# All attention projections of a two-layer decoder trunk in seven quarter-size products

## The chip, the cores and the metric

One core of one Trainium2 chip. The metric is the device time of one execution in microseconds (us), as the median of several executions.

## The reference

Two layers on 512 tokens of width 1024, all in float32. Each layer is a token mixer (layer 0 a convolution block, layer 1 gated linear attention, GLA), a cross-attention to 256 memory tokens, and a mixture of experts. XX

```python
for i in range(DEPTH):
    h = rms_norm(x, norm_mix[i])
    if i % 2 == 0: x = x + conformer_conv(h, ...)
    else:          x = x + gla_mixer(h, ...)           # ends in: ... silu(r)) @ gla_w_o
    x = x + mem_cross_attn(rms_norm(x, norm_xattn[i]), mem_n, ...)
    x = x + hier_moe(rms_norm(x, norm_ffn[i]), ...)

def mem_cross_attn(h, m, w_q, w_kv, w_o):              # 4 heads of 256
    q = (h @ w_q).reshape(B, S, XATTN_HEADS, XATTN_HD)
    k, v = ...(m @ w_kv)
    p = softmax(einsum('bshd,bmhd->bhsm', q, k) * XATTN_HD ** -0.5)
    return einsum('bhsm,bmhd->bshd', p, v).reshape(B, S, D_MODEL) @ w_o
```

## The kernel before

The residual xT and the normed hT are kept transposed, as 8 chunks of 128 features by 512 tokens, and each projection matrix comes as two tiles of 1024 x 512 in a ring of six weight slots. A tile is multiplied in one of two ways: as four chunks, each one output bank filled by eight products of 128x512; or, as `product` does it, by Winograd's form of Strassen's scheme, in seven products s = 1, 2, 6, 7, 5, 4, 3 of quarter size (a 512x256 block by a 512x256 block), where GpSimd makes sums of the weight blocks, VectorE sums of the input blocks (`x_sum`), and VectorE and ScalarE (`added`, `copied`) collect the results of two banks. Before the change one of the two tiles of `w_q`, of the cross-attention's `w_o` and of the GLA's `w_o` goes the second way, and the other goes the first way. In the cross-attention the four chunks of the second query tile lie between the scores, the transposed probabilities (`turn`) and the value products of the heads, so that TensorE has work while a softmax runs. After the output projection the tokens are turned for the experts (`turn_h`), the router's logits and the sums of squares of the norm are formed, VectorE finds each token's experts, and the expert stage begins.

Of the kernel before, what the change touches and what calls it, by code (L numbers as in the profile page):

```python
# [26 lines left out]
P = 128  # L27
D = 1024
T = 512
DEPTH = 2  # L30
# [46 lines left out]
HT_BANK = [2, 3, 2, 3, 4, 2, 3, 6]  # L77
# [17 lines left out]
ORDER = {2: [2, 3, 0, 1, 6, 7, 4, 5], 5: [0, 1, 2, 3, 6, 7, 4, 5], 3: [0, 1, 6, 7, 4, 5, 2, 3], 6: [0, 1, 6, 7, 4, 5, 2, 3]}  # L95
# [34 lines left out]
def build(nc, a, out):  # L130
# [18 lines left out]
    with ExitStack() as ctx:  # L149
# [210 lines left out]
        def place(i, c):  # L360
            return ORDER[i].index(c) if i in ORDER else c

        def wait_x(eng, i, c):

            if i in ORDER:
                u = {2: mixed_co[c // 4], 5: mixed_o, 3: mixed_xo[0], 6: mixed_xo[1]}[i]
                if c // 4 != u.i:
                    eng.wait_ge(*read({5: ("go", c), 3: ("xo", 0, c), 6: ("xo", 1, c)}[i]))
                else:
                    for j in ((2, 3) if c % 4 < 2 else (5, 4)):  # L370
                        eng.wait_ge(*read(("mix", u.no, j)))
# [55 lines left out]
        mixed_co = [Mixed(0, "conv_out", i, i, 0, (2 * i, 2 * i + 1), False) for i in range(2)]  # L427
        mixed_qk = [Mixed(1, "gla_in", i, 4 + i, 3, (2 * i, 2 * i + 1), False) for i in range(2)]
        mixed_v = [Mixed(1, "gla_v", i, 6 + i, 3, (2 * i, 2 * i + 1), True) for i in range(2)]
        mixed_r = [Mixed(1, "gla_r", i, 8 + i, 3, (0, 1), True) for i in range(2)]  # L430
        mixed_o = Mixed(1, "gla_o", 1, 10, 4, (6, 7), False)
        mixed_xq = [Mixed(l, "xq", 0, (2, 11)[l], (1, 5)[l], (4, 5), False) for l in range(DEPTH)]
        mixed_xo = [Mixed(l, "xo", 1, (3, 12)[l], (2, 6)[l], (5, 6), False) for l in range(DEPTH)]
        LAST_OF_SRC = [1, 2, 3, 9, 10, 11, 12]

        def quarter(u, cols, rows):

            tiled = slot_of(tile_no[(u.layer, u.kind, u.i)]).rearrange("p (k n) -> p k n", k=C)
            ks = slice(rows, C, 2) if u.kind == "gla_o" else slice(4 * rows, 4 * rows + 4)
            return tiled[:, ks, 256 * cols:256 * cols + 256]  # L440
# [10 lines left out]
        def x_quarter(x, rows, half):  # L451
            return x[:, 4 * rows:4 * rows + 4, 256 * half:256 * half + 256]
# [15 lines left out]
        def _(pe):  # L468
# [40 lines left out]
            def norm_sums(i):  # L509
                pe.wait_ge(norm_sum, i - 1)  # L510
                token_sums(("rs", i), [dg[:, :, :].rearrange("p t s -> p (t s)")])
# [21 lines left out]
            def product(u, s, x, wait=None):  # L533
# [8 lines left out]
                if s in (6, 7, 4):  # L542
# [4 lines left out]
                right = {1: lambda: x_quarter(x, 0, 0), 2: lambda: x_quarter(x, 1, 0), 6: lambda: x_sum(u.layer, 2),  # L547
                         7: lambda: x_sum(u.layer, 3), 5: lambda: x_sum(u.layer, 1), 4: lambda: x_sum(u.layer, 4),
                         3: lambda: x_quarter(x, 1, 1)}[s]()
                key = ("mix", u.no, s)  # L550
                b = take(key, u.banks[s in (2, 7, 4)])
                for a in range(2):
                    part = slice(a * P, (a + 1) * P)
                    for k in range(4):
                        if wait is not None and a == 0:
                            wait(k)
                        lhs, rhs = (right[:, k, part], left[:, k, :]) if u.by_token else (left[:, k, part], right[:, k, :])
# [3 lines left out]
                mm.then_inc(bank_full[b], 1)  # L561
# [29 lines left out]
            def attention(l):  # L591
                def scores(h):
                    if h < 2:
                        for j in ((2, 3), (5, 4))[h]:
                            pe.wait_ge(*read(("mix", mixed_xq[l].no, j)))
                    else:
                        for c in (2 * h, 2 * h + 1):
                            pe.wait_ge(*read(("q", l, c)))
                    for sp in range(2):
                        b = take(("s", l, h, sp))  # L600
# [7 lines left out]
                def turn(h):  # L608
                    pe.wait_ge(p_ready, 8 * l + 2 * h + 2)
                    for mc in range(2):  # L610
                        transposes(("pt", l, h, mc),
                                   [probs[:, (2 * h + t // 2) % 4, t % 2, mc * P:(mc + 1) * P] for t in range(TT)])

                def values(h):
                    for mc in range(2):
                        pe.wait_ge(*read(("pt", l, h, mc)))
                    for c in (2 * h, 2 * h + 1):
                        b = take(("o", l, c))
                        group(bank(b), lambda mc: vM[:, mc, c * P:(c + 1) * P],
                              lambda mc: pT[h % 2][mc], 2).then_inc(bank_full[b], 1)  # L620

                ni = 2 + 3 * l
                u = mixed_xq[l]
                wq = []

                def query(c):
                    if c == 4:
                        wq.append(tile(l, "xq", 1, ("q", l, 7)))
                    project_chunk(wq[0], c % 4, ("q", l, c), hT)

                product(u, 1, hT, lambda k: wait_h(pe, ni, k))
                product(u, 2, hT, lambda k: wait_h(pe, ni, 4 + k))
                product(u, 6, hT)
                product(u, 7, hT)
                pe.wait_ge(norm_sum, ni - 1)
                token_sums(("rs", ni), [dg[:, :, :].rearrange("p t s -> p (t s)")], 0)
                for j in (5, 4, 3):
                    product(u, j, hT)
                plan.next = 6
                query(4)  # L640
# [43 lines left out]
                return w  # L684

            def xo(l, w):
                ni = 3 + 3 * l

                order = ORDER[ni]

                def logits(c0):
                    if c0 == order[0]:
# [5 lines left out]
                    for c in (c0, c0 + 1):  # L698
                        o = SL * (c % 2)
                        mm = pe.matmul(PS[o:o + SL, LOGIT_BANK * BANK:(LOGIT_BANK + 1) * BANK], wr[:, c, :], hT[:, c, :],  # L700
                                       start=(c0 == order[0]), stop=(c0 == order[C - 2]))
                    if c0 == order[C - 2]:
# [34 lines left out]
                turn_h(3)  # L737
# [213 lines left out]
            xo(0, attention(0))  # L951
# [3 lines left out]
            def moe(l):  # L955
                b = take(("cs", l))
# [1452 lines left out]
```

## Time and profile before

| | |
|---|---|
| time, median of 3 runs | 1851.54 us (1851.01 to 1852.71) |
| the profiled execution, its own time | 1849.1 us |
| its span | 1847.4 us |
| TensorE (PE) busy | 1799.8 us, 97% |
| VectorE (DVE) busy | 713.6 us, 39% |
| ScalarE (ACT) busy | 383.4 us, 21% |
| GpSimd (POOL) busy | 293.4 us, 16% |
| share of the chain that ended last | PE 87%, DVE 10% |
| mean granted TensorE clock | 0.987 |

Times inside the profile are counted from the start of its span. A matrix product of 32-bit floats appears as two instructions, so a chunk of eight products is a row of x16, and a quarter-size product of 2 x 4 is also a row of x16. Products are pipelined, and the durations of neighbouring rows overlap a little: from start to start is the better measure.

### The profile page before, as it was taken

How to read it: one execution, taken by the hardware profiler on the slowest of the kernel's cores; microseconds unless marked ns; L12 is line 12 of the kernel's file. 1: busy time of each engine (PE TensorE's matmuls, PEld its weight loads, DVE VectorE, ACT ScalarE, POOL GpSimd, SP SyncE). 2: the span in 40 equal slices, each digit the busy share in tenths (PEclk: the TensorE clock that was granted, in tenths of full speed). 3: DMA queues.
4: the chain of work that ended last, by engine and by line, in shares of the span. 5: the costliest groups of instructions: out<-in, count | busy, mean ns of one | idle time of the engine just before them, and what ended most of it. 6: DMA issues, size and time to landing. Idle time of an engine off the chain costs nothing.

```text
span 1847.4 us, 20038 instructions
## 1 busy us (share of the span) xinstructions
PE 1799.8 (97%) x8084; PEld 1029.2 (56%) x8084; DVE 713.6 (39%) x1309; ACT 383.4 (21%) x678; POOL 293.4 (16%) x204
## 2 busy tenths in 40 slices
PE   8999999998999999999999999899999999999997
PEld 5445768566444444444477875765654444444444
DVE  3999153244223222222337422624322222322224
ACT  2433311212111111111135132122211111111112
POOL 0556335011000000000063420510200000000001
PEclk9999999998999999999999999999989999999998
DMA  9204141014999999999951211302189999999993
GB/s 363 99 29 174 64 144 66 29 66 183 374 416 419 420 420 419 420 418 420 415 185 46 91 46 53 130 1 95 65 349 419 414 422 420 421 417 421 420 420 149
DMA packets 90608, 477.64 MB, mean 259 GB/s; under 512 B 7758, under 2 KB 8188, under 8 KB 40972
## 3 DMA queue, kind: packets, MB, share of 16 engines
q1 hardware_dynamic: 89164, 470.88, 63.1%
q0 software_dynamic: 736, 3.15, 0.6%
q10 hardware_dynamic: 608, 2.24, 0.3%
q8 instruction: 67, 1.10, 0.2%
q14 instruction: 33, 0.27, 0.0%
HBM read 472.05 MB, written 4.19 MB: 258 GB/s over the span
## 4 chain that ended last, share of the span: by engine, by line
PE 87%; DVE 10%; ACT 1%; issue 1%; DMA 1%; POOL 0%; SPq 0%; POOLq 0%; DVEq 0%; ACTq 0%
PE PS L772 24%; PE PS L558 16%; PE PS L800 11%; PE PS L831 7%; PE PS L814 7%; PE PS L529 5%; DVE PS L2148 5%; PE PS L485 4%; PE PS L579 2%; PE PS L670 1%; PE PS L1097 1%; PE PS L568 1%; PE PS L821 1%; PE PS L786 1%; PE PS L843 1%
## 5 line engine op out<-in xcount | busy, mean ns | idle before, releaser
L1997 DVE TENSOR_TENSOR xT<-PS,xT 128x512 f32<-128x512 f32 x256 | 161.2, 684 | 239.9 <-PE PS L814 239.9
L772 PE MATMUL PS<-ring,xg 128*64 128x512 f32 x1024 | 226.8, 595 | 0.0
L772 PE MATMUL PS<-ring,hT 128*64 128x512 f32 x1024 | 226.3, 595 | 0.0
L800 PE MATMUL PS<-ring,hT 128*64 128x512 f32 x960 | 212.6, 595 | 0.0
L558 PE MATMUL PS<-ring 128*128 128x256 f32 x832 | 186.2, 383 | 5.5 <-DVE xT L1809 4.9
L558 PEld LDWEIGHTS PS<-ring 128*128 128x128 f32 x832 | 158.5, 192 | 31.2 <-issue 9.9
L529 PE MATMUL PS<-hT,ring 128*128 128x512 f32 x384 | 166.4, 592 | 0.7 <-DVE hT L2114 0.7
L772 PEld LDWEIGHTS PS<-ring,hT 128*64 128x64 f32 x1024 | 70.8, 137 | 135.4 <-issue 134.2
L772 PEld LDWEIGHTS PS<-ring,xg 128*64 128x64 f32 x1024 | 70.7, 137 | 135.0 <-issue 133.8
L800 PEld LDWEIGHTS PS<-ring,hT 128*64 128x64 f32 x960 | 66.3, 137 | 130.4 <-issue 129.4
L2025 DVE TENSOR_TENSOR ylo<-PS,yhi 128x1024 fp32r<-128x1024 f32 (+1 forms) x32 | 38.1, 1192 | 229.9 <-ACT yhi L1533 223.1
L529 PEld LDWEIGHTS PS<-hT,ring 128*128 128x128 f32 x384 | 72.6, 190 | 88.7 <-issue 87.7
L2148 DVE SCALAR_TENSOR_TENSOR PS<-RU,R,PS 128x512 f32<-128x512 f32 x168 | 111.3, 750 | 0.0
L1309 POOL TENSOR_TENSOR ring<-ring 128x1024 f32<-128x1024 f32 x13 | 30.6, 2356 | 506.4 <-PE PS L786 491.4
L814 PE MATMUL PS<-onehotT,yhi 128*128 128x512 f32 x256 | 108.6, 424 | 1.1 <-DVE xT L1997 1.1
L2019 DVE SCALAR_TENSOR_TENSOR hT<-hT,small,PS 128x512 f32<-128x512 f32 x32 | 23.9, 748 | 208.1 <-PE PS L772 208.1
L814 PE MATMUL PS<-onehotT,ylo 128*128 128x512 f32 x256 | 101.2, 395 | 0.0
L831 PE MATMUL PS<-onehot,hhi 128*128 128x256 f32 x512 | 89.2, 298 | 0.0
L831 PEld LDWEIGHTS PS<-onehot,hhi 128*128 128x128 f32 x512 | 71.4, 195 | 24.3 <-issue 24.3
L1527 ACT ACTIVATE hT<-PS 128x512 f32<-128x512 f32 x32 | 19.1, 597 | 314.9 <-PE PS L821 314.9
L831 PE MATMUL PS<-onehot,hlo 128*128 128x256 f32 x512 | 83.6, 287 | 0.0
L814 PEld LDWEIGHTS PS<-onehotT,yhi 128*128 128x128 f32 x256 | 48.1, 188 | 61.1 <-issue 50.3
(313 smaller groups left out, 2103.1 us busy)
## 6 DMA issues: line engine op xcount, KB each, us to landing
ring<-in_moe_w_gate SPq DMA_DIRECT2D x128, 1024.0 KB, 12.4
ring<-in_moe_w_up SPq DMA_DIRECT2D x128, 1024.0 KB, 13.8
ring<-in_moe_w_down SPq DMA_DIRECT2D x128, 1024.0 KB, 10.5
ring<-in_xa_w_kv SPq DMA_DIRECT2D x16, 1024.0 KB, 7.4
ring<-in_gla_w_in SPq DMA_DIRECT2D x12, 1024.0 KB, 9.4
ring<-in_conv_w_in SPq DMA_DIRECT2D x8, 1024.0 KB, 14.8
ring<-in_xa_w_q SPq DMA_DIRECT2D x8, 1024.0 KB, 6.2
ring<-in_xa_w_o SPq DMA_DIRECT2D x8, 1024.0 KB, 6.6
```

The lines of the kernel that those rows point to most:

```text
L485: mm = pe.matmul(o, lhs(k), rhs(k), start=(k == 0), stop=(k == nk - 1))
L529: mm = pe.matmul(bank(b), w[:, k * 512 + m * P:k * 512 + (m + 1) * P], src[:, k, :], start=(k == 0), stop=(k == C - 1))
L558: mm = pe.matmul(bank(b, 256 * a, 256 * a + 256), lhs, rhs, start=(s in (1, 2, 7) and a == 0 and k == 0), stop=(a == 1 and k == 3), skip_g ...
L579: mm = pe.matmul(bank(b, (m % 2) * NMEM, (m % 2 + 1) * NMEM), w[:, k * 512 + m * P:k * 512 + (m + 1) * P], memT[:, k, :], start=(k == 0), ...
L772: mm = pe.matmul(PS[e * SL:(e + 1) * SL, kind * BANK:(kind + 1) * BANK], x[:, k, (2 * (p % 2) + e) * SL:(2 * (p % 2) + e + 1) * SL], ring[ ...
L800: mm = pe.matmul(PS[e * SL:(e + 1) * SL, (2 + half) * BANK:(3 + half) * BANK], hidT[:, k, e * SL:(e + 1) * SL], ring[:, pair_slot(l, 4 + e ...
L814: mm = pe.matmul(bank(b), w[:, c * P:(c + 1) * P], onehotT[(p - 1) % 2][:, :], start=(w is yhi), stop=(w is ylo))
L831: mm = pe.matmul(bank(b, (c - c0) * 256, (c - c0 + 1) * 256), h[:, t, c * P:(c + 1) * P], onehot[:, q % 2, t, :], start=(h is hhi and t == 0),
L1309: pool.tensor_tensor(w_sum(u, 1), quarter(u, 1, 1), quarter(u, 1, 0), ALU.add).then_inc(w_mixed, 1)
L1997: dve.tensor_tensor(xT[:, c, :], bank(XBANK + b), xT[:, c, :], ALU.add).then_inc(g[f"x_read{b}"], 1)
L2025: dve.tensor_tensor(ylo[:, 0:n], PS[:, 2 * BANK:2 * BANK + n], yhi[:, 0:n].bitcast(F32), ALU.subtract).then_inc(g["ylo_done"], 1)
L2148: ins = dve.scalar_tensor_tensor(acc, src, w, acc, ALU.mult, ALU.add)
```

## The change

All five matrices now go through seven quarter-size products in both tiles. In the query projection the first tile's seven products come in one run, and the second tile's seven products lie between the scores, transposes and values of the heads; the heads are taken in the order 1, 0, 3, 2, and the scores of the last two stand side by side after the second tile is done. In the output projections product 1 of both tiles is formed early, between the last heads, product 2 of both follows, and then products 6, 7, 5, 4, 3 of the first tile and of the second. The x sums are made once and serve both tiles. Banks, the order of chunks and the order of work on the other engines follow from it. The order of a few DVE and ACT operations inside the GLA changes as well. The diff, cut to its core:

```diff
--- before.py
+++ after.py
...
-ORDER = {2: [2, 3, 0, 1, 6, 7, 4, 5], 5: [0, 1, 2, 3, 6, 7, 4, 5], 3: [0, 1, 6, 7, 4, 5, 2, 3], 6: [0, 1, 6, 7, 4, 5, 2, 3]}
+ORDER = [2, 3, 0, 1, 6, 7, 4, 5]
+HEAD_ORDER = [1, 0, 3, 2]
...
-        mixed_co = [Mixed(0, "conv_out", i, i, 0, (2 * i, 2 * i + 1), False) for i in range(2)]
-        mixed_qk = [Mixed(1, "gla_in", i, 4 + i, 3, (2 * i, 2 * i + 1), False) for i in range(2)]
-        mixed_v = [Mixed(1, "gla_v", i, 6 + i, 3, (2 * i, 2 * i + 1), True) for i in range(2)]
-        mixed_r = [Mixed(1, "gla_r", i, 8 + i, 3, (0, 1), True) for i in range(2)]
-        mixed_o = Mixed(1, "gla_o", 1, 10, 4, (6, 7), False)
-        mixed_xq = [Mixed(l, "xq", 0, (2, 11)[l], (1, 5)[l], (4, 5), False) for l in range(DEPTH)]
-        mixed_xo = [Mixed(l, "xo", 1, (3, 12)[l], (2, 6)[l], (5, 6), False) for l in range(DEPTH)]
-        LAST_OF_SRC = [1, 2, 3, 9, 10, 11, 12]
+        mixed_co = [Mixed(0, "conv_out", i, i, 0, ((6, 7), (2, 3))[i], False) for i in range(2)]
+        mixed_qk = [Mixed(1, "gla_in", i, 6 + i, 3, (2 * i, 2 * i + 1), False) for i in range(2)]
+        mixed_v = [Mixed(1, "gla_v", i, 8 + i, 3, (2 * i, 2 * i + 1), True) for i in range(2)]
+        mixed_r = [Mixed(1, "gla_r", i, 10 + i, 3, (0, 1), True) for i in range(2)]
+        mixed_o = [Mixed(1, "gla_o", i, 12 + i, 4, (4 * i, 4 * i + 1), False) for i in range(2)]
+        mixed_xq = [[Mixed(l, "xq", i, (2, 14)[l] + i, (1, 5)[l], ((0, 1), (5, 6))[i], False) for i in range(2)]
+                    for l in range(DEPTH)]
+        mixed_xo = [[Mixed(l, "xo", i, (4, 16)[l] + i, (2, 6)[l], ((7, 3), (5, 6))[i], False) for i in range(2)]
+                    for l in range(DEPTH)]
+        LAST_OF_SRC = [1, 3, 5, 11, 13, 15, 17]
...
@@ -645,51 +648,40 @@
                 else:
                     pe.wait_ge(s_back, 16)
                 scores(0)
-                query(5)
+                product(u1, 2, hT)
                 scores(1)
+                product(u1, 6, hT)
+                product(u1, 7, hT)
                 turn(0)
-                query(6)
+                product(u1, 5, hT)
+                turn(1)
                 values(0)
+                product(u1, 4, hT)
+                values(1)
+                product(u1, 3, hT)
                 scores(2)
-                turn(1)
-                query(7)
-                values(1)
                 scores(3)
+                for kind in MIXED:
+                    release[tile_no[(l, kind, l + 1)]] = ("mix", mixed_xo[l][1].no, 3)
+
+                def ready(k):
+                    pe.wait_ge(*read(("o", l, k)))
+
+                product(mixed_xo[l][0], 1, oT, ready)
                 turn(2)
-                plan.width = LOGIT_BANK
-                w = tile(l, "xo", 0, ("xo", l, 3))
-                release[tile_no[(l, "mix_x", l + 1)]] = ("mix", mixed_xo[l].no, 3)
-                release[tile_no[(l, "mix_w", l + 1)]] = ("mix", mixed_xo[l].no, 3)
-
-                def early(m, ks):
-                    if ks[0] == 0:
-                        take(("xo", l, m), LOGIT_BANK if m == 0 else None)
-                    b = plan.at[("xo", l, m)][0]
-                    for k in ks:
-                        pe.wait_ge(*read(("o", l, k)))
-                        mm = pe.matmul(bank(b), w[:, k * 512 + m * P:k * 512 + (m + 1) * P], oT[:, k, :],
-                                       start=(k == 0), stop=(k == C - 1))
-                    if ks[-1] == C - 1:
-                        mm.then_inc(bank_full[b], 1)
-
-                early(0, range(0, 4))
+                product(mixed_xo[l][1], 1, oT, None, (0,))
+                turn(3)
                 values(2)
-                turn(3)
-                early(1, range(0, 4))
                 values(3)
-                early(0, range(4, 6))
-                early(1, range(4, 6))
-                early(0, range(6, 8))
-                early(1, range(6, 8))
-                return w
-
-            def xo(l, w):
+                product(mixed_xo[l][1], 1, oT, None, (1,))
+                for i in range(2):
+                    product(mixed_xo[l][i], 2, oT, lambda k: ready(4 + k))
+
+            def xo(l):
                 ni = 3 + 3 * l
 
-                order = ORDER[ni]
...
-                u = mixed_xo[l]
-                product(u, 1, oT)
-                product(u, 2, oT)
+                for j in (6, 7, 5, 4, 3):
+                    product(mixed_xo[l][0], j, oT)
+                u = mixed_xo[l][1]
+                product(u, 6, oT)
+                turn_h(2)
+                product(u, 7, oT)
+                turn_h(3)
+                logits(2)
+                product(u, 5, oT)
                 turn_h(0)
-                product(u, 6, oT)
                 turn_h(1)
                 logits(0)
-                for j in (7, 5, 4, 3):
-                    product(u, j, oT)
-                project_chunk(w, 2, ("xo", l, 2), oT, b=0)
+                product(u, 4, oT)
+                product(u, 3, oT)
                 turn_h(6)
                 turn_h(7)
                 logits(6)
+                logits(4)
                 turn_h(4)
-                project_chunk(w, 3, ("xo", l, 3), oT, b=1)
-                turn_h(5)
-                logits(4)
-                logits(2)
-                turn_h(2)
-                plan.next = 4
-                norm_sums(ni)
-                b = take(("lt", l))
+                norm_sums(ni, 4)
+                b = take(("lt", l), 3)
                 pe.wait_ge(s_const, 2)
                 pe.wait_ge(lgT_ready, l + 1)
                 for t in range(TT):
                     mm = pe.matmul(bank(b, t * (NG + NE), (t + 1) * (NG + NE)), lgT[:, t * P:(t + 1) * P], fold,
                                    start=True, stop=True)
                 mm.then_inc(bank_full[b], 1)
-                turn_h(3)
+                turn_h(5)
...
@@ -1087,33 +1079,23 @@
             r_part(1, (3,))
             outputs(2)
             updates(3, range(0, 4))
-            w = tile(1, "gla_o", 0, ("go", 3))
-
-            def go_part(m, b, ks):
-                if ks[0] == 0:
-                    take(("go", m), b)
-                for k in ks:
-                    pe.wait_ge(*read(("gt", k)))
-                    mm = pe.matmul(bank(b), w[:, k * 512 + (m % 4) * P:k * 512 + (m % 4 + 1) * P], goT[k],
-                                   start=(k == 0), stop=(k == C - 1))
-                if ks[-1] == C - 1:
-                    mm.then_inc(bank_full[b], 1)
-
-            go_part(0, 0, range(0, 4))
+
+            def gated_chunk(k):
+                pe.wait_ge(*read(("gt", k)))
+
+            product(mixed_o[0], 1, goT, gated_chunk)
             updates(3, range(4, 7))
-            go_part(1, 1, range(0, 4))
             outputs(3)
             turned(2)
-            go_part(2, 4, range(0, 4))
-            go_part(3, 5, range(0, 4))
-            for m, b in enumerate((0, 1, 4, 5)):
-                go_part(m, b, range(4, 6))
+            product(mixed_o[1], 1, goT)
             turned(3)
-            for m, b in enumerate((0, 1, 4, 5)):
-                go_part(m, b, range(6, 8))
-            for j in (1, 2, 6, 7, 5, 4, 3):
-                product(mixed_o, j, qT)
-            xo(1, attention(1))
+            for i in range(2):
+                product(mixed_o[i], 2, goT, lambda k: gated_chunk(4 + k))
+            for i in range(2):
+                for j in (6, 7, 5, 4, 3):
+                    product(mixed_o[i], j, goT)
+            attention(1)
+            xo(1)
             moe(1)
 
             def turn_out(c, t):
...
-                    mix_first(mixed_xq[1])
-                    mix_last(mixed_o)
+                    mix_last(mixed_o[0])
+                    mix_last(mixed_o[1])
+                    mix_first(mixed_xq[1][0])
                 else:
                     mix_first(mixed_co[0])
                     mix_first(mixed_co[1])
                     mix_last(mixed_co[0])
-                    mix_first(mixed_xq[0])
+                    mix_first(mixed_xq[0][0])
                     mix_last(mixed_co[1])
                 norm_adds(2 + 3 * l)
-                mix_last(mixed_xq[l])
-                mix_first(mixed_xo[l])
-                pool.wait_ge(*full(("o", l, C - 1)))
+                mix_last(mixed_xq[l][0])
+                mix_first(mixed_xq[l][1])
+                mix_last(mixed_xq[l][1])
+                mix_first(mixed_xo[l][0])
+                mix_first(mixed_xo[l][1])
+                pool.wait_ge(*full(("o", l, 2 * HEAD_ORDER[HEADS - 1] + 1)))
                 groups, experts = slice(0, NG), slice(NG, NG + NE)
                 pool.memset(wr[:, :, NG + NE:], 0.0).then_inc(wr_pad, 1)
                 pool.dma_start(wr[:, :, groups], a["moe_w_grp"][l].rearrange("(k p) n -> p k n", p=P)).then_inc(s_wr, 16)
                 pool.dma_start(wr[:, :, experts], a["moe_w_exp"][l].rearrange("(k p) n -> p k n", p=P)).then_inc(s_wr, 16)
                 pool.dma_start(bt[:, groups], a["moe_b_grp"][l:l + 1, :].to_broadcast([P, NG])).then_inc(s_wr, 16)
                 pool.dma_start(bt[:, experts], a["moe_b_exp"][l:l + 1, :].to_broadcast([P, NE])).then_inc(s_wr, 16)
-                mix_last(mixed_xo[l])
+                mix_last(mixed_xo[l][0])
+                mix_last(mixed_xo[l][1])
                 norm_adds(3 + 3 * l)
...
                     dve.wait_ge(*full(("mix", LAST_OF_SRC[src - 1], 4)))
-                dve.tensor_tensor(x_sum(l, 1), x_quarter(x, 0, 1), x_quarter(x, 0, 0), ALU.subtract).then_inc(x_mixed, 1)
-
-            def mix_x_rest(src, l, x):
-
-                dve.wait_ge(x_mixed, 4 * src + 1)
-                dve.tensor_tensor(x_sum(l, 2), x_quarter(x, 1, 1), x_sum(l, 1), ALU.subtract).then_inc(x_mixed, 1)
-                dve.tensor_tensor(x_sum(l, 3), x_quarter(x, 1, 1), x_quarter(x, 0, 1), ALU.subtract).then_inc(x_mixed, 1)
-                dve.wait_ge(x_mixed, 4 * src + 2)
-                dve.tensor_tensor(x_sum(l, 4), x_quarter(x, 1, 0), x_sum(l, 2), ALU.subtract).then_inc(x_mixed, 1)
+                dve.tensor_tensor(like(x, x_sum(l, 1)), x_quarter(x, 0, 1), x_quarter(x, 0, 0), ALU.subtract).then_inc(x_mixed, 1)
+
+            def mix_x_rest(src, l, x, js=(2, 3, 4)):
+
+                for j in js:
+                    if j != 3:
+                        dve.wait_ge(x_mixed, 4 * src + j // 2)
+                    rows, half, less = {2: (1, 1, like(x, x_sum(l, 1))), 3: (1, 1, x_quarter(x, 0, 1)),
+                                        4: (1, 0, like(x, x_sum(l, 2)))}[j]
+                    dve.tensor_tensor(like(x, x_sum(l, j)), x_quarter(x, rows, half), less, ALU.subtract).then_inc(x_mixed, 1)
 
             def added(u, s, dst):
 
...
+                def normalise(n):
                     for sp in range(2):
-                        unit = 2 * h + sp
-                        dve.wait_ge(*read(("s", l, h, sp)))
+                        unit = 2 * n + sp
+                        dve.wait_ge(*read(("s", l, n, sp)))
                         cols = slice(2 * unit, 2 * unit + 2)
                         link(dve.reciprocal(srec[:, cols], ssum[:, cols]))
                         r = srec[:, cols].unsqueeze(2).to_broadcast([P, 2, NMEM])
                         dve.tensor_tensor(probs[:, unit % 4], probs[:, unit % 4], r, ALU.mult).then_inc(p_ready, 1)
 
-                def values(h):
+                def values(n):
+                    h = HEAD_ORDER[n]
                     for c in (2 * h, 2 * h + 1):
                         evacuate(("o", l, c), oT[:, c, :])
 
-                added(u, 5, qT)
-                added(u, 4, qT)
+                added(u0, 5, qT)
+                added(u0, 4, qT)
                 maxima(0)
                 normalise(0)
+                added(u1, 2, qT)
                 maxima(1)
                 normalise(1)
+                added(u1, 5, qT)
                 values(0)
+                added(u1, 4, qT)
+                values(1)
                 maxima(2)
                 normalise(2)
-                values(1)
                 maxima(3)
                 normalise(3)
+                o0, o1 = mixed_xo[l]
+                for c in range(4):
+                    dve.wait_ge(*read(("o", l, c)))
+                mix_x_first(o0.src, l, oT)
+                added(o0, 1, xT)
                 values(2)
                 values(3)
+                for c in range(4, C):
+                    dve.wait_ge(*read(("o", l, c)))
+                mix_x_rest(o0.src, l, oT, (2,))
+                added(o1, 1, xT)
+                added(o0, 2, xT)
+                mix_x_rest(o0.src, l, oT, (3, 4))
+                added(o1, 2, xT)
 
             def low(l, c):
                 dve.wait_ge(hhi_ready, C * l + place(3 + 3 * l, c) + 1)
...
@@ -2050,32 +2042,20 @@
                 for d, src in ((comb[:, 0, 6:P + 6], ident), (comb[:, 1, 6:P + 6], ident), (triR[:, :], tri),
                                (onesR[:, :], ones)):
                     link(dve.tensor_copy(d, src[:, :]))
-                u, ni = mixed_xo[l], 3 + 3 * l
-                for c in range(C):
-                    dve.wait_ge(*read(("o", l, c)))
-                mix_x_first(u.src, l, oT)
-                mix_x_rest(u.src, l, oT)
-                residual(("xo", l), ni, 0)
-                residual(("xo", l), ni, 1)
-                added(u, 1, xT)
-                added(u, 2, xT)
-                low(l, 0)
-                added(u, 6, xT)
-                low(l, 1)
-                added(u, 7, xT)
-                added(u, 5, xT)
-                added(u, 4, xT)
-                gained(ni, 6)
-                gained(ni, 7)
-                added(u, 3, xT)
-                gained(ni, 4)
-                gained(ni, 5)
-                residual(("xo", l), ni, 2)
+                ni = 3 + 3 * l
+                for u in mixed_xo[l]:
+                    for j in (6, 7, 5, 4):
+                        added(u, j, xT)
+                        if u.i == 1 and j in (7, 5):
+                            for c in ((2, 3) if j == 7 else (0, 1)):
+                                low(l, c)
+                    for c in (4 * u.i + 2, 4 * u.i + 3):
+                        gained(ni, c)
+                    added(u, 3, xT)
+                    for c in (4 * u.i, 4 * u.i + 1):
+                        gained(ni, c)
                 low(l, 6)
                 low(l, 7)
-                low(l, 4)
-                residual(("xo", l), ni, 3)
-                low(l, 5)
 
             dve.wait_ge(s_constp, NCONST)
             dve.memset(u[:, :, 0:KW - 1], 0.0).then_inc(s_const, 1)
...
@@ -2340,20 +2320,28 @@
             gated(2)
             states(3, range(4, 7))
             gated(3)
-            for c in range(C):
+            added(mixed_o[0], 1, xT)
+            for c in range(4):
                 dve.wait_ge(*read(("gt", c)))
-            mix_x_first(4, 1, qT)
-            mix_x_rest(4, 1, qT)
-            for c in range(4):
-                residual(("go",), 5, c)
-            for j in (1, 2, 6, 7, 5, 4):
-                added(mixed_o, j, xT)
-            gained(5, 6)
-            gained(5, 7)
-            mix_x_first(5, 1, hT)
-            added(mixed_o, 3, xT)
-            gained(5, 4)
-            gained(5, 5)
+            mix_x_first(4, 1, goT)
+            added(mixed_o[1], 1, xT)
+            for c in range(4, C):
+                dve.wait_ge(*read(("gt", c)))
+            mix_x_rest(4, 1, goT, (2,))
+            added(mixed_o[0], 2, xT)
+            mix_x_rest(4, 1, goT, (3, 4))
+            added(mixed_o[1], 2, xT)
+            for i in range(2):
+                for j in (6, 7, 5, 4):
+                    added(mixed_o[i], j, xT)
+                for c in (4 * i + 2, 4 * i + 3):
+                    gained(5, c)
+                if i == 1:
+                    dve.wait_ge(h_ready, 5 * C + 4)
+                    mix_x_first(5, 1, hT)
+                added(mixed_o[i], 3, xT)
+                for c in (4 * i, 4 * i + 1):
+                    gained(5, c)
             attention(1)
             xo(1)
             moe(1)
```

## Rows read from the trace of the kernel before

**Rows 1.** Timeline of PE in layer 0's cross-attention: start us, us, engine, line, operands, count

```profile
296.30 7.07 PE L558 MATMUL PS<-hT,ring 128*128 128x256 f32 x32
303.20 7.07 PE L558 MATMUL PS<-ring 128*128 128x256 f32 x32
...
321.36 7.03 PE L529 MATMUL PS<-hT,ring 128*128 128x512 f32 x16
328.23 3.62 PE L485 MATMUL PS<-RK,RU 128*128 128x256 f32 x16
```

**Rows 2.** Timeline of PE in layer 1's GLA output projection; in brackets idle time before

```profile
1159.03 7.07 PE L558 MATMUL PS<-RU,ring 128*128 128x256 f32 x32
1170.96 16.27 PE L558 MATMUL PS<-ring 128*128 128x256 f32 x64 [4.86 <-DVE xT L1809]
```

**Rows 3.** Timeline, all engines, of the end of layer 0's output projection

```profile
437.71 1.28 POOL L1294 TENSOR_TENSOR dg<-memT,dg 128x512 f32<-128x512 f32 x1 [7.87 <-ACT memT L1395]
...
439.14 1.00 PE L494 MATMUL PS<-ones,dg 128*128 128x1 f32 x8
```

More of the change, by code:

```diff
@@ L360, in place @@
         def place(i, c):
-            return ORDER[i].index(c) if i in ORDER else c
+            return ORDER.index(c) if i in (2, 3, 5, 6) else c
         def wait_x(eng, i, c):
[L365 to L371, printed above, removed]
+            if i in (2, 3, 5, 6):
+                u = {2: mixed_co, 5: mixed_o, 3: mixed_xo[0], 6: mixed_xo[1]}[i][c // 4]
+                for j in ((2, 3) if c % 4 < 2 else (5, 4)):
+                    eng.wait_ge(*read(("mix", u.no, j)))
             else:
@@ L451, in x_quarter, with x_chunk, like @@
         def x_quarter(x, rows, half):
-            return x[:, 4 * rows:4 * rows + 4, 256 * half:256 * half + 256]
+            cols = slice(256 * half, 256 * half + 256)
+            if x is goT:
+                return qT.rearrange("p (j h) t -> p h j t", j=2)[:, 2 * rows:2 * rows + 2, :, cols]
+            return x[:, 4 * rows:4 * rows + 4, cols]
+        def x_chunk(x, rows, half, k):
+            cols = slice(256 * half, 256 * half + 256)
+            return goT[4 * rows + k][:, cols] if x is goT else x[:, 4 * rows + k, cols]
+        def like(x, part):
+            return part.rearrange("p (h j) t -> p h j t", j=2) if x is goT else part
         def result(u, dst, s):
@@ L531, in project_chunk, with product @@
                 mm.then_inc(bank_full[b], 1)
-            def product(u, s, x, wait=None):
+            def product(u, s, x, wait=None, parts=(0, 1)):
                 n = tile_no[(u.layer, u.kind, u.i)]
@@ L546, in product @@
                         3: lambda: quarter(u, 0, 1)}[s]()
-                right = {1: lambda: x_quarter(x, 0, 0), 2: lambda: x_quarter(x, 1, 0), 6: lambda: x_sum(u.layer, 2),
-                         7: lambda: x_sum(u.layer, 3), 5: lambda: x_sum(u.layer, 1), 4: lambda: x_sum(u.layer, 4),
-                         3: lambda: x_quarter(x, 1, 1)}[s]()
+                right = {1: lambda k: x_chunk(x, 0, 0, k), 2: lambda k: x_chunk(x, 1, 0, k), 3: lambda k: x_chunk(x, 1, 1, k),
+                         6: lambda k: x_sum(u.layer, 2)[:, k, :], 7: lambda k: x_sum(u.layer, 3)[:, k, :],
+                         5: lambda k: x_sum(u.layer, 1)[:, k, :], 4: lambda k: x_sum(u.layer, 4)[:, k, :]}[s]
                 key = ("mix", u.no, s)
-                b = take(key, u.banks[s in (2, 7, 4)])
-                for a in range(2):
+                b = take(key, u.banks[s in (2, 7, 4)]) if 0 in parts else plan.at[key][0]
+                for a in parts:
                     part = slice(a * P, (a + 1) * P)
@@ L591, in attention, with scores @@
             def attention(l):
[L592 to L598, printed above, removed]
+                def scores(n):
+                    h = HEAD_ORDER[n]
+                    for j in ((2, 3), (5, 4))[h % 2]:
+                        pe.wait_ge(*read(("mix", mixed_xq[l][h // 2].no, j)))
                     for sp in range(2):
-                        b = take(("s", l, h, sp))
+                        b = take(("s", l, n, sp))
                         for st in range(2):
@@ L606, in scores, with turn @@
                         mm.then_inc(bank_full[b], 1)
-                def turn(h):
-                    pe.wait_ge(p_ready, 8 * l + 2 * h + 2)
+                def turn(n):
+                    pe.wait_ge(p_ready, 8 * l + 2 * n + 2)
                     for mc in range(2):
-                        transposes(("pt", l, h, mc),
-                                   [probs[:, (2 * h + t // 2) % 4, t % 2, mc * P:(mc + 1) * P] for t in range(TT)])
-                def values(h):
+                        transposes(("pt", l, n, mc),
+                                   [probs[:, (2 * n + t // 2) % 4, t % 2, mc * P:(mc + 1) * P] for t in range(TT)])
+                def values(n):
+                    h = HEAD_ORDER[n]
                     for mc in range(2):
-                        pe.wait_ge(*read(("pt", l, h, mc)))
+                        pe.wait_ge(*read(("pt", l, n, mc)))
                     for c in (2 * h, 2 * h + 1):
@@ L619, in values @@
                         group(bank(b), lambda mc: vM[:, mc, c * P:(c + 1) * P],
-                              lambda mc: pT[h % 2][mc], 2).then_inc(bank_full[b], 1)
+                              lambda mc: pT[n % 2][mc], 2).then_inc(bank_full[b], 1)
                 ni = 2 + 3 * l
[L623 to L636, printed above, removed]
+                u0, u1 = mixed_xq[l]
+                product(u0, 1, hT, lambda k: wait_h(pe, ni, k))
+                product(u0, 2, hT, lambda k: wait_h(pe, ni, 4 + k))
+                product(u0, 6, hT)
+                product(u0, 7, hT)
+                norm_sums(ni, 7)
                 for j in (5, 4, 3):
-                    product(u, j, hT)
-                plan.next = 6
-                query(4)
+                    product(u0, j, hT)
+                plan.width = 5
+                plan.next = 2
+                product(u1, 1, hT)
                 if l == 0:
@@ L700, in logits @@
                         mm = pe.matmul(PS[o:o + SL, LOGIT_BANK * BANK:(LOGIT_BANK + 1) * BANK], wr[:, c, :], hT[:, c, :],
-                                       start=(c0 == order[0]), stop=(c0 == order[C - 2]))
-                    if c0 == order[C - 2]:
+                                       start=(c0 == ORDER[0]), stop=(c0 == ORDER[C - 2]))
+                    if c0 == ORDER[C - 2]:
                         mm.then_inc(bank_full[LOGIT_BANK], 1)
@@ L950, in _ @@
                 product(mixed_co[1], j, sT)
-            xo(0, attention(0))
+            attention(0)
+            xo(0)
             branches = []
             def moe(l):
-                b = take(("cs", l))
+                b = take(("cs", l), 5)
                 for j in range(2):
@@ L1302, in mix_first @@
                     pool.wait_ge(ring_ld[n % RING][h], 16 * loads[n])
-                if u.no in (0, 1):
+                if u.layer == 0 and u.no < 2:
                     pool.wait_ge(*full(release[tile_no[(0, "mix_w", 0)] - RING]))
-                elif u.no in (4, 5):
+                elif u.kind == "gla_in":
                     pool.wait_ge(seg[0]["y_full"], YS)
@@ L1421, in attention, with softmax @@
             def attention(l):
-                def softmax(h):
-                    if h >= 2:
-                        act.wait_ge(*full(("pt", l, h - 2, 1)))
+                def softmax(n):
+                    if n >= 2:
+                        act.wait_ge(*full(("pt", l, n - 2, 1)))
                     for sp in range(2):
-                        unit = 2 * h + sp
+                        unit = 2 * n + sp
                         act.wait_ge(nm_ready, 8 * l + unit + 1)
-                        b = plan.at[("s", l, h, sp)][0]
+                        b = plan.at[("s", l, n, sp)][0]
                         for st in range(2):
@@ L1435, in softmax, with turn @@
                         ins.then_inc(bank_read[b], 1)
-                for c in ORDER[2 + 3 * l]:
+                for c in ORDER:
                     square(2 + 3 * l, c)
-                def query(c):
-                    evacuate(("q", l, c), qT[:, c, :])
-                def turn(h):
-                    if h >= 2:
-                        act.wait_ge(*full(("o", l, 2 * (h - 2) + 1)))
-                    for mc in range(2):
-                        evacuate(("pt", l, h, mc), pT[h % 2][mc])
-                u = mixed_xq[l]
-                copied(u, 1, qT)
-                copied(u, 6, qT)
-                copied(u, 7, qT)
+                def turn(n):
+                    if n >= 2:
+                        act.wait_ge(*full(("o", l, 2 * HEAD_ORDER[n - 2] + 1)))
+                    for mc in range(2):
+                        evacuate(("pt", l, n, mc), pT[n % 2][mc])
+                u0, u1 = mixed_xq[l]
+                copied(u0, 1, qT)
+                copied(u0, 6, qT)
+                copied(u0, 7, qT)
                 norm_root(2 + 3 * l)
-                copied(u, 3, qT)
-                query(4)
+                copied(u0, 3, qT)
+                copied(u1, 1, qT)
                 softmax(0)
-                query(5)
                 softmax(1)
+                copied(u1, 6, qT)
+                copied(u1, 7, qT)
                 turn(0)
-                query(6)
+                turn(1)
+                copied(u1, 3, qT)
                 softmax(2)
-                turn(1)
-                query(7)
                 softmax(3)
@@ L1477, in xo @@
                 act.activation(small[:, 150:151], ones[:, 0:1], ACT.Sqrt)
-                square(ni, 0)
-                square(ni, 1)
-                high(0)
-                high(1)
+                for c in (2, 3, 0, 1):
+                    square(ni, c)
+                for c in (2, 3, 0, 1):
+                    high(c)
                 for c in (6, 7, 4, 5):
@@ L1484, in xo @@
                 high(6)
-                square(ni, 2)
                 high(7)
-                high(4)
-                square(ni, 3)
-                high(5)
                 act.wait_ge(*full(("lg", l)))
@@ L1811, in attention @@
             def attention(l):
-                u, ni = mixed_xq[l], 2 + 3 * l
+                u0, u1 = mixed_xq[l]
+                ni = 2 + 3 * l
                 dve.wait_ge(h_ready, C * ni + C)
-                mix_x_rest(u.src, l, hT)
-                added(u, 2, qT)
+                mix_x_rest(u0.src, l, hT)
+                added(u0, 2, qT)
                 norm_recip(ni)
@@ L2260, in _ @@
             dve.wait_ge(q_scaled, C)
+            added(mixed_v[0], 5, vG)
             staged(0)
-            added(mixed_v[0], 5, vG)
+            added(mixed_v[0], 4, vG)
             staged(1)
-            added(mixed_v[0], 4, vG)
             staged(2)
             added(mixed_v[1], 2, vG)
-            staged(3)
             for j in range(2):
                 link(dve.memset(masked[j], 0.0))
-            for s in (5, 4):
-                added(mixed_v[1], s, vG)
+            added(mixed_v[1], 5, vG)
+            staged(3)
+            added(mixed_v[1], 4, vG)
             def mask(h):
```

48 lines of the change are left out of this document (22 added, 26 removed).

## The prediction

> TensorE bounds the kernel here: it is busy for 97% of the span, and in the attention its rows follow each other almost without idle time. So what counts is the work that it loses and the holes that open or close between its rows.
>
> Two quarter-size products take 6.90 us from start to start, so a tile of seven takes 24.2 us; a chunk takes 6.87 us, so a tile of four takes 27.5 us [rows 1]. Each converted tile saves 3.3 us. Five are converted, one in the GLA and two in each cross-attention: 16.5 us, all on the path.
>
> In the GLA's output projection TensorE waits 4.86 us for VectorE, which makes its four input sums only after the last gated chunk and adds the plain chunks before product 1 is collected; the four products behind the hole take 16.27 us instead of 13.8 [rows 2]. After the change product 1 of both tiles is collected before most sums are made, and product 2 of both tiles covers the first of the rest, so I expect this hole to close: 4.9 + 2.5 = 7.4 us.
>
> Against this stands the end of each output projection. The last thing finished there was one chunk, whose square reached the sum of the norm through one GpSimd add of 1.28 us, just ahead of the sums of squares on TensorE [rows 3]. Now the last product finishes two chunks, so a second add follows: about 1 us for each layer, 2 us together.
>
> The sum is 16.5 + 7.4 - 2 = 21.9 us, or 1829.6 us. The softmax of the last two heads has less work to hide under, and GpSimd's weight sums now run beside it; I put 1 us on that.
>
> The strongest way to the other side: these two heads, the sums and the wait for gated chunks each open holes of 4 to 5 us in both layers, behind which TensorE also runs slower, which eats the gain and ends at about 1856 us.
>
> I predict 1830.5 us, between 1825 and 1839; faster by over 0.2% 0.94, within 0.2% 0.03, slower 0.03.

## The result, and the profile after

The change acts on five 1024 x 1024 projections: `w_q` and `w_o` of the cross-attention in both layers, and `w_o` of the GLA.

| | before | after |
|---|---|---|
| time, median | 1851.28 us (1849.44 to 1852.71) | 1823.79 us (1822.85 to 1826.32) |
| ratio, 95% interval | | 0.9854 (0.9837 to 0.9871) |
| span of the profiled execution | 1847.4 us | 1821.0 us |

The kernel became 27.5 us faster by the medians; 21 us were forecast, and the time lies 1.2 us under the range. The first part of the page after, busy time, share of the span and instructions:

```profile
span 1821.0 us, 20642 instructions
## 1 busy us (share of the span) xinstructions
PE 1782.4 (98%) x8324; PEld 1073.9 (59%) x8324; DVE 738.4 (41%) x1324; ACT 382.7 (21%) x678; POOL 341.8 (19%) x224
```

TensorE's busy time fell by 17.4 us, from 1799.8, and the span by 26.4 us: about a third of the gain is waiting that went away, not busy time. Where it went is seen by cutting both timelines at the same pieces of work, by the starts of PE's rows (us):

| from ... to | before | after | difference |
|---|---|---|---|
| start ... last values product of the memory | 227.70 | 230.04 | +2.3 |
| ... first query product, layer 0 (convolution's output projection) | 68.60 | 63.16 | -5.4 |
| ... first gather of the experts, layer 0 (attention) | 155.55 | 148.14 | -7.4 |
| ... first product of layer 1 (experts) | 483.34 | 484.44 | +1.1 |
| ... first query product, layer 1 (GLA) | 255.33 | 245.88 | -9.4 |
| ... first gather of the experts, layer 1 (attention) | 155.45 | 148.31 | -7.1 |
| ... end | 501.43 | 501.03 | -0.4 |

The 2.3 us at the start come from one weight tile, for which TensorE waited 3.28 us instead of 2.23, and from the 64 products behind it, which took 15.59 us instead of 14.05. The change does not touch this stretch, and over all seven profiled runs this wait lies between 2.2 and 3.5 us. The stretch of the convolution's output projection, which was converted in both kernels and is not in the forecast, became 5.4 us shorter.

The lines after the change stand against those of before. The two query tiles up to the first scores of layer 0 (timeline of PE), for [rows 1]:

```profile
293.20 7.07 PE L569 MATMUL PS<-hT,ring 128*128 128x256 f32 x32
300.11 7.07 PE L569 MATMUL PS<-ring 128*128 128x256 f32 x32
...
314.82 7.07 PE L569 MATMUL PS<-hT,ring 128*128 128x256 f32 x32
321.72 3.62 PE L496 MATMUL PS<-RK,RU 128*128 128x256 f32 x16
```

A pair of products still takes 6.91 us, and after the second tile's product 1 the scores begin at once. From 293.20 to the end of the row at 429.08 PE shows no idle time at all: the softmax of the last two heads found enough work to hide under.

The GLA's output projection, for [rows 2], without a hole, and 13.82 us to the row that follows it:

```profile
1130.22 7.07 PE L569 MATMUL PS<-RU,ring 128*128 128x256 f32 x32
1137.12 13.98 PE L569 MATMUL PS<-ring 128*128 128x256 f32 x64
1150.94 3.62 PE L569 MATMUL PS<-RU,ring 128*128 128x256 f32 x16
```

The end of layer 0's output projection, for [rows 3], with two adds behind the last product and a wait for them; in layer 1 it is the same:

```profile
427.73 2.75 POOL L1276 TENSOR_TENSOR dg<-memT,dg 128x512 f32<-128x512 f32 x2 [0.71 <-ACT memT L1383]
...
430.58 1.05 PE L505 MATMUL PS<-ones,dg 128*128 128x1 f32 x8 [0.84 <-POOLq L1278]
431.49 1.06 PE L725 MATMUL PS<-small,lgT 128*128 128x36 f32 x8
```

And the list of whom PE waited for (us in total, times, longest), first before, then after:

```profile
PE PS L960 <- DVE hlo L1861: 13.7, 2, 6.9
...
PE PS L558 <- DVE xT L1809: 4.9, 1, 4.9
PE PS L558 <- ACT hT L1386: 3.8, 1, 3.8
```

```profile
PE PS L952 <- DVE hotR L1879: 9.0, 4, 3.8
...
PE PS L505 <- POOLq L1278: 1.7, 2, 0.8
PE PS L1037 <- issue: 1.7, 1, 1.7
...
PE PS L569 <- DVE xT L1784: 0.8, 1, 0.8
```

Three waits of before are gone or shorter: for VectorE's `hlo` ahead of the expert counts (line 960 before; at line 952 after it is `hotR` that is waited for), for VectorE's `xT` in the GLA, and for ScalarE ahead of the convolution's output projection, where 0.8 us for VectorE's `xT` are left. Two are new: the sum of the norm, and 1.65 us in the GLA (L1037). The profile puts the latter down to "issue"; but in the kernel these products wait for the last of VectorE's state updates, whose row starts at 1118.53 for 1.51 us and so ends at 1120.04, and L1037 starts at 1120.15.

### The profile page after: what moved, and what is told of

The parts are those of the page before. It is cut to its first block, busy times and chain, and to the rows that moved or that the text cites. A ratio compares the mean times of both kernels' runs of the same rounds, so it can differ in the third digit from the quotient of the medians.

```text
span 1821.0 us, 20642 instructions
## 1 busy us (share of the span) xinstructions
PE 1782.4 (98%) x8324; PEld 1073.9 (59%) x8324; DVE 738.4 (41%) x1324; ACT 382.7 (21%) x678; POOL 341.8 (19%) x224
## 4 chain that ended last, share of the span: by engine, by line
PE 87%; DVE 10%; issue 1%; ACT 1%; DMA 1%; POOL 0%; POOLq 0%; SPq 0%; DVEq 0%; ACTq 0%
PE PS L763 25%; PE PS L569 22%; PE PS L791 12%; PE PS L822 7%; PE PS L805 7%; DVE PS L2128 5%; PE PS L496 5%; PE PS L591 2%; PE PS L812 1%; PE PS L580 1%; PE PS L777 1%; PE PS L540 1%; PE PS L834 1%; DMA ring<-in_xa_w_kv 1%; DVE PS L2126 1%
## 5 line engine op out<-in xcount | busy, mean ns | idle before, releaser
L569 PE MATMUL PS<-ring 128*128 128x256 f32 x1152 | 257.1, 382 | 4.4 <-DVE RC L1784 2.9
L569 PEld LDWEIGHTS PS<-ring 128*128 128x128 f32 x1152 | 218.5, 191 | 40.9 <-issue 11.7
L1291 POOL TENSOR_TENSOR ring<-ring 128x1024 f32<-128x1024 f32 x18 | 42.7, 2374 | 580.0 <-PE PS L777 490.5
L540 PE MATMUL PS<-hT,ring 128*128 128x512 f32 x256 | 110.1, 592 | 0.7 <-DVE hT L2094 0.7
L540 PEld LDWEIGHTS PS<-hT,ring 128*128 128x128 f32 x256 | 48.6, 190 | 61.7 <-issue 60.9
```

The source lines that it names most:

```text
L569: mm = pe.matmul(bank(b, 256 * a, 256 * a + 256), lhs, rhs, start=(s in (1, 2, 7) and a == 0 and k == 0), stop=(a == 1 and k == 3), skip_g ...
L1291: pool.tensor_tensor(w_sum(u, 1), quarter(u, 1, 1), quarter(u, 1, 0), ALU.add).then_inc(w_mixed, 1)
```

## The experiments

The forecast had nothing for the convolution's projection and a loss ahead of the experts, where the trace shows gains. The theory is that two choices of output banks that came with the change, and GpSimd's new order in the GLA, each close or shorten a hole (idle time of TensorE between two products) by themselves, and that the converted tiles give the rest. The rival is that the conversion and the new order of products close these holes.

### e1: only the banks of the convolution's output projection

```diff
-        mixed_co = [Mixed(0, "conv_out", i, i, 0, (2 * i, 2 * i + 1), False) for i in range(2)]
+        mixed_co = [Mixed(0, "conv_out", i, i, 0, ((6, 7), (2, 3))[i], False) for i in range(2)]
```

> The kernel before, with only the banks of the convolution's output projection changed, from 0 and 1 for its first tile to 6 and 7 (second tile still 2 and 3). Theory: in the kernel before, TensorE idles 3.77 us ahead of that projection because bank 0 and 1 are emptied late by ScalarE, and the first two products behind the hole take 9.66 us instead of 6.9; on banks 6 and 7 nobody is late, so both disappear and about 0.8 us of waiting remains: 3.8 + 2.7 - 0.8 = 5.5 us faster, about 1845.8 us. Rival: the hole closed in the changed kernel because the work ahead of it ran 2.3 us later there, and the banks have no part in it: hole still 3 to 4 us, time within 1 us of the kernel before.

Measured: 1846.48 us against 1851.23, ratio 0.9971 (0.9961 to 0.9982). The timeline of the kernel before (ACT and PE), and then that of this run (PE):

```profile
240.59 4.04 ACT L1612 ACTIVATE RU<-RC,vecT 128x512 f32<-128x512 f32 x6 [2.03 <-DVE RC L2171]
...
244.53 1.06 ACT L1386 ACTIVATE hT<-PS 128x512 f32<-128x512 f32 x2
...
245.36 9.66 PE L558 MATMUL PS<-RU,ring 128*128 128x256 f32 x32 [3.77 <-ACT hT L1386]
```

```profile
244.21 7.07 PE L558 MATMUL PS<-RU,ring 128*128 128x256 f32 x32
252.13 4.12 PE L558 MATMUL PS<-ring 128*128 128x256 f32 x18 [0.85 <-DVE xT L1809]
```

ScalarE empties the banks of the memory's values (L1386) only behind six activations; the projection's first product wants one of these banks. On banks 6 and 7 it starts at once, although nothing was converted here. The theory holds. This trace alone does not exclude the rival, as the last values product started 2.8 us later here too (230.47 against 227.70). But with the banks of this projection left as they were it started at 230.89 in the run of e2 and at 230.50 in that of e5, and the hole was there, 3.80 and 3.82 us long. So the rival falls.

### e2: only the bank of the expert counts

```diff
-                b = take(("cs", l))
+                b = take(("cs", l), 5)
+                plan.next = 7
```

(The second line keeps the banks of what comes later as they were.)

> The kernel before, with only the bank of the table of expert counts changed, in both layers, from 6 to 5. Theory: in the kernel before the counts wait for VectorE to split the last turned chunk, which lies in bank 6 too; on bank 5 they begin once the one-hot of the first choice is done, as in the changed kernel: from the logit fold to the first gather of the expert stage 9.85 us instead of 11.85, 2.0 us per layer, less what a slower TensorE takes back, 3 to 4 us faster in all, about 1847.8 us. Rival: the shorter way from the fold to the gather comes from the other order of the turned chunks, and the bank alone does nothing: 11.85 us as before, time within 1 us.

Measured: 1847.54 us against 1851.23, ratio 0.9979 (0.9969 to 0.9988). PE at the end of layer 0's attention, before and then in this run: the logit fold (L734), the counts (L960, L961) and the first gather (L831).

```profile
440.00 1.06 PE L734 MATMUL PS<-small,lgT 128*128 128x36 f32 x8
...
448.42 0.47 PE L960 MATMUL PS<-hotR,triR 128*128 128x128 f32 x1 [6.89 <-DVE hlo L1861]
...
451.85 1.20 PE L831 MATMUL PS<-onehot,hhi 128*128 128x256 f32 x4
```

```profile
443.46 1.06 PE L734 MATMUL PS<-small,lgT 128*128 128x36 f32 x8
...
448.90 0.44 PE L961 MATMUL PS<-hotR,triR 128*128 128x128 f32 x1 [3.91 <-DVE hotR L1888]
...
450.83 0.47 PE L961 MATMUL PS<-hotR,triR 128*128 128x128 f32 x1 [0.92 <-DVE hotR L1888]
...
453.41 1.20 PE L831 MATMUL PS<-onehot,hhi 128*128 128x256 f32 x4
```

From the fold to the gather 9.95 us instead of 11.85, 1.9 us for this layer and as much for the other (9.84 against 11.74): the counts of the first choice now run while VectorE still looks for the second. The theory holds.

### e3: only GpSimd's order in the GLA

```diff
-                    mix_first(mixed_xq[1])
                     mix_last(mixed_o)
+                    mix_first(mixed_xq[1])
```

> The kernel before, with only GpSimd's order changed in layer 1: the first three weight sums of the query projection come after the last sum of the GLA's output projection, not ahead of it. Theory: the hole of 4.86 us in that projection comes from VectorE's input sums, which take 3.3 us each while GpSimd makes weight sums and 1.2 us alone; without GpSimd beside them all four take 1.2 us, VectorE collects product 1 about 6 us earlier, the hole closes and the four products behind it take 13.8 instead of 16.3 us: 7.2 us faster, about 1844.1 us. Rival: VectorE's order of work is the cause (it collects the four plain chunks ahead of product 1), and GpSimd only a small part: the hole shrinks by less than 2 us and at least 3 us of it stay.

Measured: 1844.30 us against 1851.23, ratio 0.9959 (0.9944 to 0.9973). GpSimd and VectorE before, then VectorE and PE in this run:

```profile
1152.63 2.36 POOL L1309 TENSOR_TENSOR ring<-ring 128x1024 f32<-128x1024 f32 x1
1152.82 3.26 DVE L1792 TENSOR_TENSOR ring<-RU 128x1024 f32<-128x1024 f32 x1 [13.50 <-ACT RU L1386]
1155.07 3.21 POOL L1311 TENSOR_TENSOR ring<-ring 128x1024 f32<-128x1024 f32 x1
1156.12 3.25 DVE L1797 TENSOR_TENSOR ring<-RU,ring 128x1024 f32<-128x1024 f32 x1
...
1162.58 1.21 DVE L1800 TENSOR_TENSOR ring<-RU,ring 128x1024 f32<-128x1024 f32 x1
...
1170.14 1.47 DVE L1809 TENSOR_TENSOR xT<-PS,xT 128x512 f32<-128x512 f32 x2
```

```profile
1156.01 1.23 DVE L1792 TENSOR_TENSOR ring<-RU 128x1024 f32<-128x1024 f32 x1 [13.50 <-ACT RU L1386]
1157.27 1.23 DVE L1797 TENSOR_TENSOR ring<-RU,ring 128x1024 f32<-128x1024 f32 x1
...
1162.23 7.07 PE L558 MATMUL PS<-RU,ring 128*128 128x256 f32 x32
...
1169.13 13.98 PE L558 MATMUL PS<-ring 128*128 128x256 f32 x64
```

The hole of 4.86 us and the slow products behind it [rows 2] are gone although VectorE still collects the plain chunks ahead of product 1. So with VectorE's order as it was, GpSimd's work beside VectorE opened the hole; the rival, by which GpSimd is only a small part, falls. Whether VectorE's order alone would close the hole too was not tried. By an estimate from the rows of before it would: the last sum ends at 1163.79, TensorE is busy with products 1 and 2 until 1166.10, and the collection of product 1 (L1809, 0.7 us) waits until 1170.14 only because the plain chunks lie between.

### e4: the three edits together, no tile converted

The edits of e1, e2 and e3 in one kernel.

> The kernel before with these three edits together and no tile converted. Theory: they add up, 5.5 + 3.5 + 7.2 = 16.2 us faster, about 1835 us, and the conversion of the five tiles itself is then worth what is left to the changed kernel, about 11 us: 16.5 us less 1.65 us of a new wait in the GLA, 1.7 us of a later sum of squares and some slower rows behind the router. Rival: the five tiles are worth their full 16.5 us and more, and the three edits only about 10 us, because a hole that is closed reappears further on: about 1841 us.

Measured: 1836.16 us against 1851.23, ratio 0.9915 (0.9898 to 0.9932), 15.1 us by the medians. Alone they gave 4.8, 3.7 and 6.9, together 15.4: they add up. To the changed kernel 1836.16 - 1823.79 = 12.4 us remain for the conversion with its new order of work and its new waits. Of the two numbers expected here, 1835 and 1841, the first was met to 1.2 us.

### e5: the two bank choices undone in the changed kernel

```diff
-HT_BANK = [0, 1, 2, 0, 1, 2, 0, 1]
+HT_BANK = [0, 1, 2, 0, 1, 2, 0, 5]
...
-        mixed_co = [Mixed(0, "conv_out", i, i, 0, ((6, 7), (2, 3))[i], False) for i in range(2)]
+        mixed_co = [Mixed(0, "conv_out", i, i, 0, (2 * i, 2 * i + 1), False) for i in range(2)]
```

> The changed kernel with two bank choices undone: the first tile of the convolution's output projection back on banks 0 and 1, and in both layers the table of expert counts in the same bank as the last turned chunk (bank 5 for both). All tiles stay converted. Theory: in the kernel before, the first edit alone took 4.8 to 5.4 us off and the second 3.7 to 3.9 us, by medians and intervals; if they are worth the same in the changed kernel, undoing them costs 8.5 to 9.3 us, so about 1832.7 us, with a hole of 3 to 4 us ahead of the convolution's output projection and about 2 us more from the logit fold to the first gather, per layer. Rival: in the changed kernel the other order of work hides these waits anyway, and the extra gain comes from converted tiles that are worth more than 3.3 us each: less than 2 us slower, under 1826 us.

Measured: 1832.80 us (1829.70 to 1833.63), 9.0 us above the changed kernel's 1823.79. The kernel before took 1850.53 us beside it, a ratio of 0.9895 (0.9875 to 0.9915); by that comparison the loss is 9.8 us, as the gain fell from 27.5 to 17.7 us. Both waits are back (waits of PE):

```profile
PE PS L952 <- DVE hlo L1853: 12.7, 2, 6.3
...
PE PS L569 <- ACT hT L1374: 3.8, 1, 3.8
```

From the logit fold to the first gather of layer 0 now pass 12.01 us, where the changed kernel has 9.85. The theory holds in the changed kernel too.

## Why the prediction missed: two gains that stand beside the converted tiles

The kernel became faster, as forecast, but by 27.5 us (ratio 0.9854, 0.9837 to 0.9871) where the sum was 21.9 us and the forecast 1830.5 us, with 1825 to 1839 as its range; measured were 1823.79 us. The main cause of the outcome is in two parts: with five tiles converted from four chunks of 6.87 us to seven products of 3.45 us, TensorE has 16.5 us less to do, and three edits that came along (two choices of output banks and the order of GpSimd's sums in the GLA) close or shorten holes, the idle times between TensorE's products. (In this kernel a product may start only when VectorE or ScalarE has emptied the output bank that it will fill, so the choice of a bank is the choice of what to wait for.) These three edits alone, with no tile converted, brought the kernel before from 1851.23 to 1836.16 us, 15.1 us; the conversion with its new order and the waits that it opens is the other 12.4 us.

- **Five tiles at 3.3 us: nearly right.** Pairs of products take 6.91 us after the change and took 6.90 before it. From its first query product to the logit fold each attention became 5.4 us shorter, although a new wait of 0.84 us stands in this stretch; so its two tiles gave 6.3 us of the 6.6.
- **The hole in the GLA's output projection, 7.4 us: the size was right, the cause was half of it.** The prediction blamed the order in which VectorE makes the four input sums and collects the plain chunks, and left GpSimd out. With only GpSimd's order changed (its first weight sums for the query projection moved behind the last sum for this projection) the kernel before took 1844.30 us, 6.9 us less, and the hole was gone with VectorE's order as it was: the sums take 1.2 us each alone and 3.3 us beside GpSimd's sums, and three of them were delayed so by some 6 us in all. The trace of before had both durations side by side. (From start to start the four products behind the hole took 16.1 us; the prediction compared a row's duration, 16.27, with 13.8, so by starts its term is 7.2 us.) In the changed kernel both orders are new. That VectorE's order alone would have closed the hole too is an estimate from the rows and was not run, so that the term came out right is luck in part.
- **The end of the attention, 2 us lost: wrong in sign.** The wait that was named is there: 0.84 us per layer, for the second GpSimd add. But the change also takes the table of expert counts and the last turned chunk apart into two output banks. In the kernel before they share one, so the counts of both choices wait until VectorE has split that chunk, after its whole search for the experts; TensorE idles 6.89 us. With only the bank of the table changed, the kernel before took 1847.54 us, 3.7 us less, because from the logit fold to the first gather of the experts 9.95 us pass instead of 11.85.
- **The convolution's output projection: missing from the sum.** Its tiles were converted before, and the prediction didn't look at it. But its first tile moved from banks 0 and 1, which ScalarE empties late, to 6 and 7. With only this changed, the kernel before took 1846.48 us, 4.8 us less: a hole of 3.77 us and the slow products behind it (9.66 instead of 6.9 us for two) disappear.
- **1 us for the softmax of the last heads: not needed.** No idle time appears in either layer between the first query product and the wait for the second GpSimd add. A wait that the prediction didn't have appeared in the GLA instead: 1.65 us, ahead of the last head's output products, which now follow its state updates with no projection work between; no other order was tried there.

So the step that failed is the sum of holes that open or close: it put the end of the attentions at a loss of 2 us, where 3.7 us gained stand against 1.7 us lost, and the convolution's output projection at nothing, where it is 4.8 us. The two bank choices behind both, undone in the changed kernel, cost 9.0 us (1832.80 us), and this time lies inside the range. The terms, corrected, stand at 16.5 + 4.8 + 3.7 + 6.9 = 31.9 us less 1.65 and 1.7 us of new waits, 28.5 us, against 27.5 measured; the last microsecond is within what executions of one kernel differ by (1822.85 to 1826.32 us). The 6.9 us were measured in the kernel before alone; in the changed kernel GpSimd's order was not undone. The conversion is worth 12.4 us, near the 16.5 - 3.4 = 13.1 that the terms give, and the two attentions, at 6.3 us in place of 6.6, would account for most of the difference.

## What to carry to other kernels

Before the sum is made, go through the list of waits of the busiest engine one by one, and ask of each whether any line of the diff touches what it waits for: the bank, the order of the engine that frees it, or what runs beside that engine. All three holes that closed or shrank here stood in that list, with 3.8, 4.9 and twice up to 6.9 us, and both waits on a bank went away by the choice of another bank alone. And a step on a helper engine that takes 3.3 us where the same step takes 1.2 us elsewhere in the trace was here the sign of a neighbour, not of more work.

## What the runs showed of the hardware

VectorE's sums of two operands in SBUF (128x1024) took 1.22 us alone and 3.26, 3.25 and 3.37 us while GpSimd made sums of its own, and GpSimd's went from 2.36 to 3.2 and 3.3 us: their rows end in turn, as if each waited for the other. With GpSimd's work moved away all four took 1.22 or 1.23 us. The Trainium skill, "SBUF — State Buffer", section "Who interferes with whom", says that a VectorE instruction with two SBUF inputs contends with a GpSimd instruction that reads SBUF, calls this contention an exclusive lock, and says that issue order decides who blocks. The trace agrees: a GpSimd sum of 2.36 us had begun 0.19 us before the VectorE sum of 3.26 us, and the VectorE sum ended 1.09 us after GpSimd's had ended, near the 1.22 us that it takes alone.

What a hole costs behind it did not follow from its length in these two executions. Windows of the timeline behind the router's hole in layer 0, of the kernel before and then of the one after (us; busy time of PE, PEld, DVE, ACT, POOL; granted clock; DMA):

```profile
448.40:455.30 6.90, 6.88 (x32) 6.88 (x33) 4.58 (x23) 0.00 (x0) 0.00 (x0) 0.50 1.00 418
```

```profile
436.80:447.00 10.20, 9.25 (x42) 9.17 (x43) 7.75 (x35) 0.80 (x2) 0.00 (x0) 0.50 1.01 426
```

Before, TensorE idled 6.89 us and then ran at a granted clock of 0.50, the lower level of 1.2 GHz, for 6.9 us. After, it idled only 3.81 us, and 0.92 us once more, and ran at 0.50 for 10.2 us. From the first gather to the first expert product this took back 1.05 us (9.68 us before, 10.73 after) of the 2.0 us that the layer had won there.
